# Blocks 2 and 3 of x asked for at once, not behind the first weight tile

### What is the reference?

```python
xn = rms_norm(h, g);  z = xn @ w_in            # z = q | k | v | glu_a | glu_b, 3584 columns
attn = sliding_window_attention(rope(q), rope(k), v, sinks)       # window 128
conv = silu(layer_norm(depthwise_conv(glu_a * sigmoid(glu_b))))   # width 31
h = h + concat(attn, conv) @ w_out
h = h + relu(rms_norm(h) @ w_up)**2 @ w_down   # 8192 hidden columns
y = rms_norm(h)
```

### Which lines change?

SyncE no longer waits for the landing of the first weight tile (`d_w[0]`) before it asks for x's blocks 2 to 9. The waits for a free buffer (`s_xn`) stay.

```diff
             e.dma_start(out=snk[:], in_=sinks_d).then_inc(d_sink, 16)
-            e.wait_ge(d_w[0], 16)
             for b in range(2, 10):
                 if b >= 4:
                     e.wait_ge(s_xn, b - 3)
                 e.dma_start(out=xs[b % 4][:], in_=xin[b * 128:(b + 1) * 128, :]).then_inc(d_xs[b % 4], 16)
```

### Where does the old version spend its time?

How to read it: one execution, slowest core, us unless ns; L and a number is a source line. 1 busy time by engine, 2 the same in 40 slices (tenths; PEclk the granted TensorE clock), 3 DMA queues, 4 the chain that set the end, 5 groups by cost and what they waited for, 6 DMA issues and landing times.

```text
span 1645.0 us, 24347 instructions; the slowest of 8 cores (1628.6 to 1645.0 us)
## 1 busy us (share of the span) xinstructions
PE 1507.2 (92%) x9172; PEld 796.2 (48%) x9172; DVE 534.3 (32%) x1092; ACT 321.7 (20%) x746; POOL 61.0 (4%) x66
## 2 busy tenths in 40 slices
PE   2899988998699766799999999999999999999997
PEld 1444545555244334465445665445665445665443
DVE  2622777665432431122221222222222112222227
ACT  3633222222732221111000111000111000111222
POOL 0000000000000000000000000000000000000000
PEclk9999999998899888899999999999999999999998
DMA  9896464553675429455345345336436336435436
GB/s 208 183 134 72 78 98 86 104 95 71 168 187 88 52 32 169 59 73 82 51 68 85 53 64 91 51 58 90 58 53 95 59 52 87 67 52 85 70 52 230
DMA packets 118016, 148.52 MB, mean 90 GB/s; under 512 B 4240, under 2 KB 102288, under 8 KB 115888
## 3 DMA queue, kind: packets, MB, share of 16 engines
q0 software_dynamic: 98592, 93.95, 40.9%
q1 hardware_dynamic: 19312, 53.02, 11.4%
HBM read 216.65 MB, written 15.99 MB: 141 GB/s over the span
## 4 chain that ended last, share of the span: by engine, by line
PE 86%; DMA 3%; ACT 3%; issue 3%; DVE 3%; another core or an unknown queue 1%; SPq 1%; DVEq 0%; ACTq 0%; POOL 0%; POOLq 0%
PE pb L574 31%; PE pb L591 30%; PE pb L556 6%; PE pb L353 6%; PE pb L380 3%; PE pb L392 3%; PE pb L547 2%; DMA W<-w_in 2%; SPq L1223 1%; ACT Pb L728 1%; PE sc L436 1%; DMA MT<-UT 1%; PE pb L418 1%; PE sc L337 1%
## 5 line engine op out<-in xcount | busy, mean ns | idle before, releaser
L574 PE MATMUL pb<-xT,W 128*128 128x384 bf16 x3072 | 503.9, 327 | 22.5 <-DMA W<-w_up 22.4
L591 PE MATMUL pb<-W,AT 128*128 128x512 bf16 x2304 | 497.9, 379 | 0.0
L574 PEld LDWEIGHTS pb<-xT,W 128*128 128x128 bf16 x3072 | 301.5, 98 | 223.9 <-issue 27.0
L591 PEld LDWEIGHTS pb<-W,AT 128*128 128x128 bf16 x2304 | 225.4, 98 | 271.4
L817 ACT ACTIVATE rtmp<-pb 128x384 f32<-128x384 f32 x192 | 94.3, 491 | 804.0 <-PE pb L574 804.0
L1149 DVE TENSOR_TENSOR AT<-rtmp 128x384 bf16<-128x384 f32 x192 | 107.3, 559 | 419.5 <-ACT rtmp L817 419.5
L1160 DVE TENSOR_TENSOR h<-h,pb 128x512 f32<-128x512 f32 x144 | 99.0, 688 | 377.1 <-PE pb L591 377.1
L353 PE MATMUL pb<-W,xT 128*128 128x512 bf16 x448 | 104.4, 388 | 5.4 <-DMA W<-w_in 5.3
L657 ACT ACTIVATE sqscr<-h 128x512 bf16<-128x512 f32 x72 | 45.2, 628 | 178.3 <-DVE h L1081 93.5
L380 PE MATMUL pb<-xT,W 128*128 128x384 bf16 (+1 forms) x384 | 76.2, 357 | 0.9 <-ACT QT L699 0.9
L353 PEld LDWEIGHTS pb<-W,xT 128*128 128x128 bf16 x448 | 43.3, 100 | 55.2 <-issue 10.5
(11 more groups left out here) (149 smaller groups left out, 844.9 us busy)
## 6 DMA issues: line engine op xcount, KB each, us to landing
W<-w_up POOLq DMA_DIRECT2D x16, 2048.0 KB, 20.5
W<-w_down POOLq DMA_DIRECT2D x16, 2048.0 KB, 16.1
MT<-UT SPq DMA_DIRECT2D x128, 104.0 KB, 2.3
xs<-xin SPq DMA_DIRECT2D x10, 1024.0 KB, 8.6
h<-xin SPq DMA_DIRECT2D x4, 2304.0 KB, 20.1
W<-w_in POOLq DMA_DIRECT2D x8, 1024.0 KB, 17.1
W<-w_out POOLq DMA_DIRECT2D x4, 2048.0 KB, 22.8
y<-h SPq DMA_DIRECT2D x8, 1024.0 KB, 4.6
```

The costliest lines, as they stand in the source:

```text
L574: ins = e.matmul(PB[n % 4][:, 0:384], W[tile % 2][:, kc, fc * 128:(fc + 1) * 128], xT2[:, kc, tg * 384:(tg + 1) * 384], start=(kc == 0), s ...
L591: ins = e.matmul(PB[6 + k][:], AT[:, c, (b - 1) * 128:b * 128], W[tile % 2][:, c, :], start=(c == 0), stop=(c == 15))
```

### What were the times without the change?

| | before |
|---|---|
| time, median of 3 (lowest to highest) | 1643.16 us (1642.44 to 1645.77) |
| time of the profiled execution | 1646.56 us |
| its span (slowest core, core 4) | 1645.0 us |
| spans of the 8 cores | 1628.6 to 1645.0 us |
| TensorE busy with matmuls | 1507.2 us (92%) |
| VectorE, ScalarE busy | 534.3 us (32%), 321.7 us (20%) |
| SyncE's queue (x, gains, tables, shifts, outputs) | 53.02 MB, 11.4% of 16 DMA engines |
| GpSimd's queue (weights, converted to bf16) | 93.95 MB, 40.9% |

### Did it help?

New time over old: 1.0096, so slower.

The changed kernel takes 1658.28 us (median of 4; 1655.19 to 1665.15) against 1642.8 us before: ratio 1.0096, 95% interval 1.006 to 1.0132. It is slower by about 15 us.

A forecast was written before the change was run, and what follows sets the result against it. The prediction took the full DMA engines to set the pace: the tile 15 to 19 us late, less 6 us gained, shifts the end by 9 to 13 us from 1642.8 us. It forecast 1653 us, range 1646 to 1660, slower 0.82.

The forecast's parts named there:

- The DMA engines are full, so x can only come earlier at the tile's cost: Before the first projection: DMA share 0.98 in 23 to 29 us, so asking for anything earlier pushes something else back.
- Five blocks go ahead: In x's queue before the first weight tile: up to five blocks, 2 to 6, 19 us of DMA, come first.
- A block costs the tile 3.8 us: At the first weight tile: 3.8 us per 1.05 MB block at 274 GB/s; tile lands at 44 to 48 us, 15 to 19 late.
- 6 us come back: At block 2's projection: it starts about 13 us after block 0's, not 19.2, since block 2 is normed during TensorE's wait.
- The shift, 9 to 13 us, reaches the end: After block 2's projection: the engines set the pace, so the shift of 9 to 13 us stays to the end.
- The other side: At the first tile: delay at most 3 us, 6 gained leave 3, time 1640 us; chances: faster 0.07, within 0.2% 0.11.

### Why was the prediction right?

The main cause: taking away SyncE's wait for the landing of the first weight tile let five blocks of x, not two, go ahead of the first weight tile on DMA engines that were already full. The first projection started at 45.0 instead of 29.8 us (means of the cores), and with five blocks that nobody reads put there instead, it started at 44.7 us and the kernel had the same ratio to before, 1.0096.

The forecast was 1653 us, between 1646 and 1660, and a slower kernel; measured were 1658.28 us against 1642.8 before. The direction and the mechanism of the loss were right. That the time itself lies in the range owes something to the width of the range: a net shift of 9 to 13 us was forecast, and the time moved by 15.5. Step by step:

- **The DMA engines are full, so x can only come earlier at the tile's cost.** Right. The share of the DMA engines is 0.98 in 23 to 29 us before and 1.05 after. In 23 to 39 us x's queue moved 4.09 MB in 563 packets and the tile's 0.58 MB in 568.
- **Five blocks go ahead, because the wait also held back blocks 4 to 6, whose buffers are free before the tile lands.** Right. From 20 to 45 us x's queue moved 5.23 MB on the slowest core, which is five blocks; block 6 may be asked for once block 2 is normed, which was at 31.2 us and not at the 27 reckoned, still well before the tile. With only blocks 2 and 3 early and the wait put in front of block 4, the first projection started at 35.4 us and the time was 1646.27 us (ratio 1.0017). The other three blocks make 9.7 of the 15.2 us.
- **A block costs the tile 3.8 us, 19 us in all, so that the tile lands 15 to 19 us late.** The mechanism was right and the size somewhat large: 15.2 us, 3.0 us for each block. The 3.8 us came from a single stretch of 4 us in which x had the engines to itself (274 GB/s). In 40 to 50 us of the same trace, where x is alone too, it moved at 315 and 333 GB/s (rows below), which would have given 3.2 to 3.3 us for a block and about 16 us for five. Beside the tile, x moved 4.09 MB in 75.3% of 16 us, that is 12.0 us, or 3.1 us for a block of 1.05 MB. The tile's own rate was read low in the same way: 144 GB/s in 23 to 29 us, of which little was moved in the last us, and 165 in 23 to 28.
- **6 us come back, because block 2 is normed while TensorE waits.** About right in the trace. Block 2's projection starts 13.7 us after block 0's on the slowest core (19.2 before, 13 forecast), and the slow second projection went as forecast (5.46 us before, 3.62 after). By the last qkv matmul, the last on the three tiles of `w_in` for q, k and v, 5.2 us have come back (+15.2 at the first projection, +10.0 there), and the kernel with five unread blocks, as late at the first, is 4.5 us later there.
- **The shift, 9 to 13 us, reaches the end.** Right in the profiled executions: +10.0 us at the last qkv matmul and +10.9 at the last of the MLP. Not shown in the time, which grew by more; the kernel with five unread blocks, in which nothing is given back, had the same ratio.
- **The other side: a tile delayed by no more than 3 us, and 1640 us.** That needed x to leave the tile more of the engines. Even one early block of x delayed the first projection by 2.4 us, and that kernel took 1643.25 us, no faster than before.

Stretches of the kernel before in which x's queue is alone but for one small packet (start:end, length, busy time of PE, PEld, DVE, ACT, POOL, granted clock, DMA share, GB/s):

```profile
40.00:45.00 5.00, 4.36 (x23) 2.71 (x24) 4.57 (x11) 2.52 (x5) 0.00 (x0) 0.50 0.99 315
45.00:50.00 5.00, 5.00 (x35) 2.57 (x33) 0.65 (x4) 2.15 (x3) 0.00 (x0) 0.90 0.99 333
```

What stays open is how much of the gain reaches the time. Over all executions the mean span of a core grew by 14.6 us (1635.9 to 1650.5), while the two profiled executions differ by 10.8. The profiled execution of before is not one of the 20 behind that mean and would lie high among them (1637.5; 1633.9 to 1638.2), and that of the changed kernel is the lowest of its four (1648.3; the others 1649.8 to 1652.3). The executions vary by a few us in later stages: with blocks 2 and 3 early, 1.7 us more appear in the first MLP group alone, which the change doesn't touch. In the mean span the changed kernel is 1.4 us shorter than the one with five unread blocks, where the trace shows 4.5 at the last qkv matmul; with four executions each, spread over 4 and 2 us, that is no clear gain. So the loss through the tile is shown in the time; the 5 us given back are shown in the trace only.

### What carries over to other kernels?

A wait that seems to hold back two transfers can hold back a whole queue; list all that may start once it is gone, with the waits that remain, before pricing it. On full DMA engines what counts is which transfer is needed first, and here the queue of large packets took most of the engines beside the one of small packets: 75.3% of their time for 8 KB rows of x, 28.0% for 1 KB pieces of a converted weight tile. A rate for pricing a transfer is better read from several stretches than from one. In these runs asking for data earlier was worth the idle time it took out of the chain minus the delay of what it overtook, and one early block just broke even (1643.25 us).

### What did the runs show of the hardware?

While both x's queue and the weights' queue had work, they moved nearly the same number of packets: 563 beside 568 in the changed kernel (23 to 39 us) and 559 beside 573 with only blocks 2 and 3 early (17 to 27 us), though x's packets carried on average seven times the bytes in the first case and nearly four times in the second.

TensorE's granted clock fell in other places than before. In the kernel before it was 0.50 (1.2 GHz) in 40 to 45 us, in the second projection, which took 5.46 us, after an idle time of about 6 us behind the first. In the changed kernel the second projection took 3.62 us, but a later one on core 0 took 5.30, in a stretch with 0.73 granted, after 74 to 80 us with 4.90 us of matmuls in 6 at the full 2.4 GHz (stretches of the changed kernel: start:end, length, busy time of PE, PEld, DVE, ACT, POOL, granted clock, DMA share, GB/s):

```profile
74.00:80.00 6.00, 4.90 (x38) 2.72 (x36) 3.19 (x8) 5.05 (x12) 0.00 (x0) 1.00 1.05 130
80.00:85.00 5.00, 4.18 (x25) 2.16 (x26) 4.28 (x10) 2.94 (x5) 0.00 (x0) 0.73 1.11 155
```

Why it fell there, and on some cores only, these runs don't show. They do show that it goes with block 2 being ready early. In the kernel before and in the one with five unread blocks the second projection is slow on every core (4.2 to 5.7 us), and no later one on the first tile is. In the four kernels with block 2 ready early the second takes 3.6 us at most, and over the eight cores 3 later ones took about 5 us in the changed kernel, 3 with blocks 2 and 3 early, 7 with block 2 alone early and 11 with blocks 2 and 3 not loaded. Each costs 1.7 us or a little less, so part of what the early block gained was lost again.
